# Prompt compression moved behind the eight samples', first pages read during the projection, position rows as extra columns, retention state as a block of 128

## The edit

- The prompt's compression is the last step (9) rather than the first (0). Its rows are loaded from the output once the eighth sample's rows have been regrouped.
- The first sample's pages are loaded during the last chunk of the projection, but for tokens 6 and 7 of each eight in the upper half, which lie where the projection still keeps rows; those eight transfers are issued behind the first compression weights. The page table is read into the buffer during the projection too.
- The position rows are two more columns of each half of `XT`, so the first sample's product has 258 columns in place of 254, and one of them is the bias.
- The diff is cut: the renaming of sequences to steps is left out, and `seq_of(step)` is 0 for the prompt.
- In steps 2 to 9 the first two groups of value rows are turned ahead of the six score products, and ScalarE copies them ahead of the scores.
- In retention the state of a pair of heads is kept as a 128 x 128 block with zeros off the diagonal. One product with it replaces two of 64 rows and 64 columns, and it comes ahead of the two products of the scores with the values, all in one bank. VectorE reads one stretch of 128 columns in place of two of 64.

```diff
                     store_queries(t - 2)
-                if n == NI - 5:
-                    for k in range(NRAW):
-                        wait(sp, f"slot_out{k}", 16 * stored_before(NI + (k - NI) % NRAW))
+                if n == NI - NT:
+                    sp.dma_start(m.pages[0:1, :], io.table).then_inc(s["pages_in"], 16)
+                if n == NI - NT + 2:
+                    sp.wait_ge(s["pages_in"], 16)
                     sp.wait_ge(s["aw_lo"], KT * NCH)
-                    load_prompt_rows(sp, s, m, io)
+                    load_first_pages(sp, s, m, io, 0)
...
                     sp.wait_ge(s["state_done"], TP * (hp + 1))
-                    sp.dma_start(io.retp[hp], m.state[hp]).then_inc(s["state_out"], 16)
-                sp.wait_ge(s["state_out"], 64)
+                    for h2 in range(2):
+                        at = slice(HD * h2, HD * h2 + HD)
+                        sp.dma_start(io.retp[hp][at, :], m.state[hp][at, at]).then_inc(s["state_out"], 16)
+                sp.wait_ge(s["state_out"], 128)
...
-                    dve.tensor_copy(m.oall[hp][:, t, :].rearrange("p (h d) -> p h d", h=2), m.banks[:, 3:5, 0:HD])
+                    dve.tensor_copy(m.oall[hp][:, t, :], m.banks[:, 3, 0:P])
                     for h2 in range(2):
...
                     wait(pe, "state_done", j)
+                    if t > 0:
+                        pe.matmul(m.banks[:, 3, 0:P], m.qd[j % 2], m.state[hp], start=True, stop=True,
+                                  skip_group_check=True)
                     for h2 in range(2):
                         at = slice(64 * h2, 64 * h2 + 64)
-                        o = m.banks[:, 3 + h2, 0:HD]
-                        pe.matmul(o, m.att[j % 2][:, h2, :], v[:, at], start=True, stop=(t == 0))
-                        if t > 0:
-                            pe.matmul(o, m.qd[j % 2][at, :], m.state[hp][at, :], start=False, stop=True)
+                        pe.matmul(m.banks[:, 3, at], m.att[j % 2][:, h2, :], v[:, at], start=(t == 0), stop=True,
+                                  skip_group_check=True)
                     pe.matmul(m.banks[:, 5, 0:P], m.kd[j % 2], v, start=True, stop=True).then_inc(s["o_done"], 1)
...
-STEPS_B = range(NB_SEQ + 3)
-SEQS_B = range(NB_SEQ + 1)
+STEPS_B = range(1, NB_SEQ + 3)
+SEQS_B = range(1, NB_SEQ + 2)
+EARLY = 6
...
+                 io.kvp.rearrange("(c t) n -> c t n", t=HCH)[:, :, 0:256]).then_inc(s["cmp_in"], 16)
+
+
+def load_first_pages(sp, s, m, io, late):
+
+    lo, hi = ((0, EARLY), (EARLY, HCH))[late]
+    for x in range(NPG // 2 if late else 0, NPG):
+        page = sp.value_load(m.pages[0:1, x:x + 1], min_val=0, max_val=NPOOL - 1)
+        half, at = divmod(x, NPG // 2)
+        a, b = (lo, hi) if half else (0, HCH)
+        dst = m.pool[16 * at:16 * at + 16, 2048 * half + 256 * a:2048 * half + 256 * b]
+        sp.dma_start(dst.rearrange("p (t n) -> p t n", n=256),
+                     io.pool[bass.ds(page, 1), :, a:b, 0:256].rearrange("a c t n -> (a c) t n")
+                     ).then_inc(s["cmp_early"], 16)
+
+
+def seq_of(step):
+
+    return step % (NB_SEQ + 1)
+
+
+def chunks_of(step):
+    return (SEQ if seq_of(step) == 0 else PAST) // CH
...
+    def block_cols(step):
+
+        return chunks_of(step) + 1 if step == 1 else chunks_of(step) - 1
...
-            sp.dma_start(m.pages[0:1, :], io.table).then_inc(s["pages_in"], 16)
+            with nc.allow_non_contiguous_dma(reason="the 32 x 64 position rows, turned"):
+                for kv in range(2):
+                    sp.dma_start(m.posT[kv], io.pos[kv]).then_inc(s["b_pos_in"], 16)
             for x, done in enumerate(("b_w_first", "b_w_in0")):
                 dst, src = (w.rearrange("p (a k) n -> p a k n", a=4)[:, :, 2 * x:2 * x + 2, :] for w in (m.w1[0], io.w1[0]))
                 for a in range(4):
                     sp.dma_start(dst[:, a, :, :], src[:, a, :, :]).then_inc(s[done], 16)
+            load_first_pages(sp, s, m, io, 1)
...
+                if q > NB_SEQ + 1:
+                    return
                 if q > NB_SEQ:
+                    sp.wait_ge(s["b_grouped"], 2 * (q - 1))
+                    load_prompt_rows(sp, s, m, io)
                     return
                 page_of.pop(q - 3, None)
                 page_of[q] = [sp.value_load(m.pages[0:1, x:x + 1], min_val=0, max_val=NPOOL - 1)
                               for x in range(NPG * (q - 1), NPG * q)]
-                sp.wait_ge(s["b_grouped"], 2 * q)
-                pages(q, m.cmpb, 0, 256, "cmp_in")
-
+                wait(sp, "b_grouped", 2 * (q - 1))
+                if q > 1:
+                    pages(q, m.cmpb, 0, 256, "cmp_in")
+
+            load_blocks(1)
+            sp.dma_start(S0, io.state_in).then_inc(s["r_state_in"], 16)
+            sp.dma_start(m.cst, io.const[:, N_LATE:]).then_inc(s["const_in"], 16)
+            load_blocks(2)
             for step in STEPS_B:
-                if step == 0:
-                    load_blocks(1)
-                    sp.dma_start(S0, io.state_in).then_inc(s["r_state_in"], 16)
-                    sp.dma_start(m.cst, io.const[:, N_LATE:]).then_inc(s["const_in"], 16)
-                elif step == 1:
+                if step == 1:
                     retention_out()
...
-            pool.wait_ge(s["cmp_early"], 16)
-            for q in range(NB_SEQ + 3):
-                if q == 1:
-                    pool.wait_ge(s["pages_in"], 16)
-                if q == 2:
-                    pool.wait_ge(s["b_kc_kept"], 1)
-                    nb = chunks_of(0) - 1
-                    rest_to_lo(pool, m.kcbP[:, :, 1, 0:nb], m.kcb[0].rearrange("p (g n) -> p g n", g=2)[:, :, 0:nb],
-                               m.kcbP[:, :, 0, 0:nb]).then_inc(s["b_kcp_lo"], 1)
-                if q >= 3:
-                    load_values(q - 2)
-                n = CH if q else HCH
-                for kv in range(2 if q <= NB_SEQ else 0):
-                    if q:
-                        pool.wait_ge(s["cmp_in"], 16 * NPG * q)
-                        pool.wait_ge(s["b_turned"], TURN_AT["kv"[kv], q - 1, 3] + 1)
+            pool.wait_ge(s["cmp_early"], 16 * (NPG + NPG // 2))
+            for step in STEPS_B:
+                if step >= 3:
+                    load_values(step - 2)
+                n = CH if seq_of(step) else HCH
+                for kv in range(2 if step in SEQS_B else 0):
+                    if step > 1:
+                        pool.wait_ge(s["cmp_in"], 16 * (NPG * (step - 1) if seq_of(step) else NPG * (NB_SEQ - 1) + 1))
+                        pool.wait_ge(s["b_turned"], TURN_AT["kv"[kv], step - 1, 3] + 1)
                     pool.tensor_copy(m.cmpg[:, kv, :, 0:n, :],
                                      m.cmpb.rearrange("p h t n -> p (h t) n")[:, 0:n, P * kv:P * kv + P]
                                      .rearrange("p t (g d) -> p g t d", g=2)).then_inc(s["b_grouped"], 1)
 
+            pool.wait_ge(s["b_kc_kept"], NB_SEQ + 1)
+            nb = chunks_of(NB_SEQ + 1) - 1
+            rest_to_lo(pool, m.kcbP[:, :, 1, 0:nb], m.kcb[0].rearrange("p (g n) -> p g n", g=2)[:, :, 0:nb],
+                       m.kcbP[:, :, 0, 0:nb]).then_inc(s["b_kcp_lo"], 1)
...
-            def position_bias(kv):
-
-                pe.wait_ge(s[f"b_w_in{kv}"], 48 if kv else 128)
-                for k in range(16):
-                    last = pe.matmul(m.banks[0:1, 4, 0:256], m.posT[kv][:, k:k + 1], m.w1[kv][:, k, :],
-                                     start=(k == 0), stop=(k == 15))
-                last.then_inc(s["b_bias"], 1)
-                pe.wait_ge(s["b_bias_row"], kv + 1)
-                for mt in range(2):
-                    last = pe.transpose(m.banks[:, 5, mt:mt + 1], m.brow[0:1, P * mt:P * mt + P], m.ident[0:1, 0:1])
-                last.then_inc(s["b_bias"], 1)
...
+            def compress(step, kv):
+                cols = block_cols(step)
+                if not (kv and 1 <= step - 1):
+                    turn_rows(step, kv, 0)
+                    turn_rows(step, kv, 1)
+                if kv == 0 and step > 1:
+                    compressed(step - 1)
+                done = 2 * (step - 1) + kv
+                if step == 1 and kv:
+                    pe.wait_ge(s["b_w_in1"], 32)
...
-                if q == 0:
-                    position_bias(kv)
-                    pe.wait_ge(s["b_bias_kept"], kv + 1)
...
                 wait(pe, "b_imp_read", q - 1)
                 wait(pe, "sc_kept", 6 * (q - 1))
                 turn_keys(q, 4)
+                if q + 1 in SEQS_B:
+                    turn_rows(q + 1, 1, 0)
+                    turn_rows(q + 1, 1, 1)
...
+            def keep_positions(kv):
+                act.wait_ge(s["b_pos_in"], 32)
+                for g in range(2):
+                    act.activation(m.XT[:, :, g, XCOLS - 2:XCOLS], m.posT[kv].rearrange("p (h j) -> p j h", h=2), ACT.Copy)
+
             def keep_bias(kv):
-                act.wait_ge(s["b_bias"], 2 * kv + 1)
```

(86 more changed lines are left out.)

49 lines of the change are left out of this document (21 added, 28 removed).

## What the kernel has to compute

```python
def compress(rows, pos_emb, w1, w2):
    L = rows.shape[0]
    nb = (L - CMP_BLK) // CMP_STRIDE + 1
    idx = np.arange(nb)[:, None] * CMP_STRIDE + np.arange(CMP_BLK)[None, :]
    blk = rows[idx] + pos_emb[None, :, None, :]
    blk = blk.transpose(0, 2, 1, 3).reshape(nb, KV_GROUPS, CMP_BLK * HEAD_DIM)
    return jax.nn.gelu(blk @ w1) @ w2
...
def nsa_sample_seq(q, gt, rows, win_cat, pages, pool, q_pos, w_pos, cw):
    pk, w1k, w2k, pv, w1v, w2v = cw
    past = pool[pages]
    past = past.reshape((-1,) + past.shape[2:])
    full = jnp.concatenate([past, rows], axis=0)
    kcb = compress(full[:, 0], pk, w1k, w2k)
    vcb = compress(full[:, 1], pv, w1v, w2v)
    cover = block_cover(full.shape[0])
    return nsa_queries(q, gt, q_pos, kcb, vcb, cover, full[:, 2], full[:, 3], win_cat[:, 0], win_cat[:, 1], w_pos)
...
def retention_chunk(state, q, k, v, lg):
    ...
    att = jnp.einsum('bihd,bjhd->bhij', q, k) * decay[None]
    o = jnp.einsum('bhij,bjhe->bihe', att, v)
    o = o + jnp.einsum('bihd,bhde->bihe', q, state) * jnp.exp((i + 1.0)[:, None] * lg[None, :])[None, :, :, None]
    k_dec = k * jnp.exp((C - 1.0 - i)[:, None] * lg[None, :])[None, :, :, None]
    state = state * jnp.exp(C * lg)[None, :, None, None] + jnp.einsum('bjhd,bjhe->bhde', k_dec, v)
    return state, o
```

## Baseline

| what | value |
|---|---|
| median of three runs | 2071.39 us (2069.8 to 2071.8) |
| profiled execution, its own time | 2072.26 us |
| span of that execution | 2070.4 us |
| mean granted TensorE clock | 0.963 |
| TensorE busy | 1891.5 us, 91% of the span |
| VectorE / ScalarE / GpSimd busy | 1066.9 / 743.5 / 709.4 us |
| TensorE, product with the first compression weights (L1157) | 252.3 us busy, 22.8 us idle ahead of it, 18.3 us of that behind ScalarE's copies (L1292) |

### One profiled run, no edit

How to read it: one execution, slowest core, us unless ns; L and a number is a source line. 1 busy time by engine, 2 the same in 40 slices (tenths; PEclk the granted TensorE clock), 3 DMA queues, 4 the chain that set the end, 5 groups by cost and what they waited for, 6 DMA issues and landing times. The chain is left out here.

```text
span 2070.4 us, 33900 instructions
## 1 busy us (share of the span) xinstructions
PE 1891.5 (91%) x12709; PEld 1667.0 (81%) x12709; DVE 1066.9 (52%) x1852; ACT 743.5 (36%) x1497; POOL 709.4 (34%) x724
## 2 busy tenths in 40 slices
PE   6999989978999999758999989799999999999997
PEld 4787767855777777547777868699999999999996
DVE  5635543563355444477777853444344344443447
ACT  4301102202333334346777853442223322233222
POOL 0111111220323222154445733264435544355440
PEclk9999999989999999869999989899999999999998
DMA  6031102148679774470000022121212112121123
GB/s 188 24 110 42 42 3 72 63 127 140 104 108 122 104 108 66 76 144 11 11 11 22 1 92 92 43 62 42 61 42 62 42 42 62 42 62 41 42 93 123
DMA packets 156964, 141.98 MB, mean 69 GB/s; under 512 B 16569, under 2 KB 138122, under 8 KB 156482
## 3 DMA queue, kind: packets, MB, share of 16 engines
q1 hardware_dynamic: 152706, 131.43, 27.5%
q0 software_dynamic: 4096, 8.40, 2.7%
HBM read 124.27 MB, written 19.69 MB: 70 GB/s over the span
## 5 line engine op out<-in xcount | busy, mean ns | idle before, releaser
L2106 PE MATMUL banks<-halves 128*128 128x258 f32 (+2 forms) x5760 | 704.0, 284 | 16.4 <-DVE core L2355 9.8
L2106 PEld LDWEIGHTS banks<-halves 128*128 128x128 f32 x5760 | 698.5, 190 | 20.7 <-issue 14.1
L446 POOL TENSOR_TENSOR halves<-core,halves 128x512 fp32r<-128x512 f32 (+3 forms) x239 | 355.5, 1497 | 460.1 <-ACT halves L442 460.1
L437 PE MATMUL banks<-hidden 128*128 128x512 f32 (+1 forms) x1344 | 308.9, 385 | 8.9 <-DVE hidden L446 8.9
L442 ACT ACTIVATE halves<-core 128x512 fp32r<-128x512 f32 (+2 forms) x253 | 173.1, 700 | 385.5 <-PE banks L2106 333.8
L437 PEld LDWEIGHTS banks<-hidden 128*128 128x128 f32 x1344 | 240.1, 191 | 54.9 <-issue 9.8
L1157 PE MATMUL banks<-arena,blocks 128*128 128x254 f32 (+1 forms) x1152 | 252.3, 376 | 22.8 <-ACT arena L1292 18.3
L1157 PEld LDWEIGHTS banks<-arena,blocks 128*128 128x128 f32 x1152 | 212.3, 197 | 49.4 <-issue 18.5
L1731 POOL TENSOR_SCALAR arena<-arena,kept 128x64 f32<-128x64 f32 (+8 forms) x192 | 123.1, 653 | 130.2 <-DVE arena L1783 128.4
L2367 DVE TENSOR_TENSOR core<-banks,core 128x516 f32<-128x516 f32 x144 | 99.2, 693 | 81.0 <-PE banks L2106 81.0
L1055 POOL DMA_DIRECT2D arena<-in_cache_kv x128 | 67.9, 530 | 211.9 <-PE banks L1201 184.6
(11 more groups left out here) (239 smaller groups left out, 2238.2 us busy)
## 6 DMA issues: line engine op xcount, KB each, us to landing
core<-in_cache_kv SPq DMA_DIRECT2D x128, 128.0 KB, 5.4
core<-in_w_gate SPq DMA_DIRECT2D x22, 512.0 KB, 4.0
core<-in_w_up SPq DMA_DIRECT2D x22, 512.0 KB, 5.3
core<-in_w_down SPq DMA_DIRECT2D x22, 512.0 KB, 4.6
core<-in_x_prompt SPq DMA_DIRECT2D x16, 512.0 KB, 3.3
arena<-in_cache_kv SPq DMA_DIRECT2D x128, 64.0 KB, 5.5
arena<-in_cache_kv POOLq DMA_DIRECT2D x128, 64.0 KB, 5.6
retention<-in_w_in SPq DMA_DIRECT2D x16, 448.0 KB, 6.2
```

The costliest lines, as they stand in the source:

```text
L437: done = pe.matmul(out, left[a], right[b], start=(first and i == 0), stop=(last and i == 2))
L446: return engine.tensor_tensor(lo, x, hi.bitcast(F32), ALU.subtract)
L2106: done = pe.matmul(out, w[a], x[b], start=(first and n == 0), stop=(last and n == 2), skip_group_check=True)
```

## Timing with the edit

Run time went up by 0.52%.

The changed kernel takes 2080.71 us (median of 5 runs, 2074.64 to 2085.02), beside 2071.39 us (2067.86 to 2073.09) for the kernel before in the same comparison. The ratio is 1.0052, with a 95% interval of 1.0034 to 1.007. It is slower by 9.3 us, and the forecast of 2053 us (2043 to 2064) was wrong in its direction.

A forecast was written before the change was run, and what follows sets the result against it. TensorE was taken to set the order in the projection and nearly everywhere in the sequences' stage. 17 + 12 - 2 - 7 = 20 us gained, 2 of it allowed for clock dips and the block's clearing, gave 2053 us (2043 to 2064).

The forecast's parts named there:

- Retention: a gain of 17 us: Projection's retention: one state product replaces two in 28 tiles, saving 0.5 to 0.8 us per tile, 14 to 21 us in all.
- Start: the first scores move from 557 to about 545 us: Start of the sequences' stage: first scores, waiting for keys issued after the sample's retention, start near 545, a gain of 12 us.
- the 475 forecast: Sequences' start: first sample's rows turned at about 475 us instead of 502.47, a gain of 27 us that doesn't last.
- Middle: 2 us lost to the early value rows: Middle steps: early turning removes 2.17 us idle, but scores start over a microsecond later; loss 0.3 us per step, 2 in all.
- End: 7 us lost net: End: prompt's compression adds about 18 us of TensorE work, filling idle time but pushing the attention's start back; net 7 later.
- The strongest way to slower: Shared bank serializes retention's products, first keys no earlier, only tail and later scores count: about 2080 us; slower given chance 0.03.

## Afterwards

### Why the prediction was wrong

The forecast was 2053 us; the kernel took 2080.71 us where the one before took 2071.39. The main cause is the new order of the sequences, in which the prompt is compressed last instead of first: with what comes along with it, it costs 17.5 us. With only the retention state as a 128 x 128 block the kernel took 2058.62 us. With the new order, the first sample's pages read early and the position rows as columns added to that (and the value rows late, as before) it took 2076.09 us on the same chip. The traces of these two put 16.0 us of it behind the values of sample 6, at the end of the sequences' stage. The forecast had counted the order as a gain of 5 us, from 12 at the start and 7 lost at the end. The early pages and the position columns weren't run apart from the order. The columns can be little of it, as thirty-two of the products that carry them took 7.13 us and thirty-two without them 7.02.

- *Retention: a gain of 17 us.* The mechanism was right, the size nearly: 14 us by itself. (0.8 us in each of 28 tiles would be 22 us and not the upper 21 of the forecast, which changes nothing.) The period of a token tile fell by 0.82 us, which over the seven tiles of a column chunk that use the state is 5.7 us, but the chunk fell by 4.2 only (66.8 to 62.5 us). The quicker TensorE now waits 1.14 us per chunk for VectorE.
- *Start: the first scores move from 557 to about 545 us, a gain of 12 on top of retention.* This is the step that failed, though its absolute time was nearly met (547.8 us). A projection that ends 14 us sooner moves the scores by itself: with the retention block alone they come at 547.7 us. So the forecast's 12 us were a part of retention's gain, counted twice, and the new order gives the first scores nothing. In the old order TensorE had 34.6 us of work in this stretch (453.65 to 502.47), nearly all of it for the prompt's compression. Taking it away left TensorE standing still for 22.7, 6.1 and 23.3 us, because what it waits for was not TensorE's. The first sample's rows were turned at 458 us, earlier than the 475 forecast, and the wait ahead of them was for the eight page transfers issued behind the weights. The second sample's pages were issued behind thirty-two page numbers read in 9.0 and 9.3 us. And the keys were issued at 526.2 us, against 524.5 in the old order with the same retention.
- *What holds the keys.* The forecast named the samples' retention ahead of them and asked no further. The sum that its square root needs was ready at 496.8 us; the root on ScalarE ran at 519.6, because ScalarE's program has the copies of the second sample's rows first. With the two exchanged the root ran at 502.3, the first scores started at 534.9 in place of 547.8 us, and the kernel took 2066.91 us, 14 to 17 less. The place of one small operation on ScalarE was worth more than all that the forecast gave the new order.
- *Middle: 2 us lost to the early value rows.* Its size is open. In the old order, turning and copying the first value rows early made no difference by itself (2070.91 us, ratio 0.9991 to 1.0013): of five steps three gained or kept their time, and two lost 1.3 and 1.7 us, where a VectorE operation of 0.27 us took 1.7 to 2.0 beside a copy of GpSimd's. In the new order the traces with and without the early value rows differ by 9 us over five steps (238.0 against 228.9), and 5.2 of that is one step in which a later sample's rows landed late. The medians differ by 4.6 (2080.71 against 2076.09), with overlapping intervals of the ratios.
- *End: 7 us lost net.* The direction was right and the size half of it. From the values of sample 6 to the attention it is 99.1 us after and 84.3 before, 14.8 more. The forecast let the compression's TensorE work fill idle time, and most of it did: with three quarters of those products left out this stretch shrank by 4.4 us only. What it missed is that the prompt's compression now stands in one row with the turning of the retention rows, their copies, the rounding of keys and the last sample's exponential on ScalarE, which started 11 us after its input was ready. With the retention rows turned in the idle time at the start the kernel took 2073.98 us, 6.7 less.
- *The strongest way to slower, 2080 us: retention gives nothing, the keys come no earlier, and the tail counts.* Two of its three parts came true: the keys no earlier than retention alone brings them, and a tail that counts. The first, that retention gives nothing, was wrong. That the number 2080 was met is luck: it was made of nothing gained and 9 us lost, and the runs show 14 gained and some 23 lost.

The sum as the runs have it: -14 for retention, +17.5 for the order, and 4.6 to 5.8 for the early value rows, the last not clear of noise. By the medians that gives the measured +9.3, but the last term is the difference that is left and not an independent check. Why the early value rows should cost something in the new order and nothing in the old one stays open; the traces point to the step with the late rows.

### What to carry to other kernels

Work that is moved out of a stretch frees time only if the engine that did it was what the next stage waited for. List what the stretch's end waits on (page numbers read, transfers issued, a square root in another engine's program) and ask what each of them would be with the work gone. When two savings point at the same event, add them once: measure the second from where the first leaves it. And when work goes to the end of a pipeline, write down the program of each engine there in its order, since long copies on ScalarE ahead of an exponential of 2 us held back the last values here, while TensorE stood idle for 7.95 us.

### What the runs showed of the hardware

- A product's time depended on its neighbours' shape. In the kernel before, a product of retention's scores with the values (128 rows, 64 columns) took 0.36 us from start to start where it stood beside a state product of 64 rows. In a chunk's first tile, which has no state product, two of them took 0.49 us together (191.15 to 191.64). With the state as a 128 x 128 block both took 0.39 us together (205.14 to 205.53). The Trainium skill, "TensorEngine Tiling (Array Packing)", section Key Properties, says that a change of the tiling mode drains TensorE; the trace agrees in direction.
- VectorE's operation on 8 x 127 values took 0.27 us alone and 2.04 us when GpSimd's copy of 1.90 us started within 0.05 us of it; it ended 0.1 us after the copy. With the square root moved ahead, a GpSimd copy took 4.69 us in place of 1.89, where a VectorE pass already under way ended 2.93 us after the copy had started, and beside the next copy a VectorE pass over 64 x 4096 values took 6.11 us in place of 4.47. The Trainium skill, "SBUF — State Buffer", section SBUF: two separate sides, describes a port pair shared by VectorE and GpSimd as an exclusive lock, whose loser blocks for the whole instruction. These traces agree with that: in each case the loser grew by about what was left of the other's instruction (1.77, 2.80 and 1.64 us).
- SyncE's sixteen page reads took 9.3 us, 0.58 us each, and SyncE issued nothing meanwhile. The sixteen transfers behind them took 11.9 us to issue.
- In the kernel before with the value rows turned early, TensorE's granted clock was 0.68 over the sixteen products behind one idle time of 2.98 us (755.95), so that they took 5.28 us, and 1.00 behind another of 2.98 us (803.52), where they took 3.59. Behind one of 1.22 us it was 1.00. A wait could thus be paid twice, once standing still and once slow, but wasn't each time.
